# Spreading the sample rows of B and C over the partitions with matmuls into PSUM in place of a round trip through DRAM

**Trace summary.** The page is one execution under the profiler, slowest core; times in us unless marked ns, Lnnn a source line. Parts: engine busy times, 40 slices in busy tenths (PEclk is TensorE's granted clock), DMA queues, the critical chain, the costliest instruction groups (busy, mean ns, idle before and its releaser), DMA issues. The chain is left out here.

```text
span 1682.7 us, 22705 instructions
## 1 busy us (share of the span) xinstructions
PE 1466.7 (87%) x7930; PEld 1141.0 (68%) x7930; DVE 716.1 (43%) x1824; ACT 525.8 (31%) x946; POOL 110.0 (7%) x150
## 2 busy tenths in 40 slices
PE   6989999999987898989989999997784888888497
PEld 3867777788775786877767757765452666666285
DVE  2047766776676001002641651461643444455312
ACT  4234244434441101022332332343441343333102
POOL 0022112111220000000000001001000000000000
PEclk7999999999998998999999999998686899899788
DMA  5075555555462440242052033104006455552211
GB/s 171 4 226 178 162 168 179 178 169 160 160 197 78 139 111 1 76 102 61 26 115 75 26 70 93 50 0 123 28 1 138 132 152 157 141 139 77 62 51 51
DMA packets 143784, 177.87 MB, mean 106 GB/s; under 512 B 46852, under 2 KB 108732, under 8 KB 143500
## 3 DMA queue, kind: packets, MB, share of 16 engines
q1 hardware_dynamic: 132120, 136.26, 28.4%
q0 software_dynamic: 11584, 40.57, 8.6%
HBM read 156.80 MB, written 24.39 MB: 108 GB/s over the span
## 5 line engine op out<-in xcount | busy, mean ns | idle before, releaser
L273 PE MATMUL psum<-arena 128*128 128x260 f32 x1536 | 348.8, 384 | 8.1 <-DMA arena<-in_ssd_w_in 8.1
L1517 PE MATMUL psum<-arena 128*128 128x260 f32 x1408 | 329.6, 390 | 3.2 <-PEq L191 2.4
L273 PEld LDWEIGHTS psum<-arena 128*128 128x128 f32 x1536 | 287.8, 190 | 55.5 <-DMA arena<-in_ssd_w_in 8.5
L1517 PEld LDWEIGHTS psum<-arena 128*128 128x128 f32 x1408 | 265.1, 192 | 59.1 <-issue 14.2
L326 PE MATMUL psum<-arena 128*128 128x128 f32 (+9 forms) x1372 | 203.0, 292 | 111.5 <-DVE arena L1809 23.3
L326 PEld LDWEIGHTS psum<-arena 128*128 128x128 f32 (+9 forms) x1372 | 157.6, 150 | 166.3 <-issue 76.5
L1075 PE MATMUL psum<-arena 128*128 128x260 f32 x656 | 151.0, 395 | 6.7 <-PEq L598 4.8
L1075 PEld LDWEIGHTS psum<-arena 128*128 128x128 f32 x656 | 128.9, 197 | 28.4 <-issue 7.5
L1212 PE MATMUL psum<-arena 128*128 128x252 f32 x512 | 123.3, 402 | 5.3 <-ACT arena L1207 5.3
L1212 PEld LDWEIGHTS psum<-arena 128*128 128x128 f32 x512 | 103.2, 204 | 22.1 <-issue 4.6
L1733 ACT ACTIVATE arena<-arena 128x128 f32<-128x128 f32 (+3 forms) x128 | 71.9, 562 | 134.3 <-DVE arena L1826 129.6
(11 more groups left out here) (261 smaller groups left out, 1510.8 us busy)
## 6 DMA issues: line engine op xcount, KB each, us to landing
arena<-in_cache_kv SPq DMA_DIRECT2D x125, 256.0 KB, 4.7
arena<-in_ssd_w_in SPq DMA_DIRECT2D x16, 1024.0 KB, 5.4
arena<-in_nsa_w_in SPq DMA_DIRECT2D x16, 1024.0 KB, 5.1
arena<-scr_rows POOLq DMA_DIRECT2D x16, 520.0 KB
arena<-in_ssd_w_in SPq DMA_DIRECT2D x16, 512.0 KB
arena<-scr_rows POOLq DMA_DIRECT2D x8, 1024.0 KB, 6.4
arena<-in_state_ssm POOLq DMA_DIRECT2D x16, 512.0 KB, 5.7
arena<-scr_bc SPq DMA_DIRECT2D x16, 512.0 KB, 4.7
```

The lines of the kernel that those rows point to most:

```text
L273: mm = nc.tensor.matmul(psum[:, b + h, 0:HALF], w[:, k, n % 2 * P:(n % 2 + 1) * P], xn[:, k, h * HALF:(h + 1) * HALF], start=(k == 0), sto ...
L1517: mm = nc.tensor.matmul(psum[:, pair + h, 0:HALF], w[:, k, at * P:(at + 1) * P], xn[:, k, h * HALF:(h + 1) * HALF], start=(k == 0), stop=( ...
```

**Starting point.**

| | before |
|---|---|
| median of 3 runs | 1688.11 us (1684.58 to 1695.89) |
| the profiled execution, its own time | 1684.58 us |
| span of its profile | 1682.7 us |
| granted TensorE clock, mean | 0.928 of full speed |
| busy: TensorE matmul, weight load | 1466.7 us (87%), 1141.0 us (68%) |
| busy: VectorE, ScalarE, GpSimd | 716.1 us (43%), 525.8 us (31%), 110.0 us (7%) |
| read back from scr_bc | 16 transfers of 512 KB, 4.7 us each from issue to landing |

**Reference program.**

```python
h_new = exp(dt * a) * h0 + (x * dt)[:, None] * b[None, :]     # b: 128 values of a group of 4 heads
y     = (h_new * c[None, :]).sum(-1) + d_skip * x             # c: 128 values of the same group
```

**Change tried.** The buffers in DRAM and the two transfers of each turn go. Selector constants (`samp`, 8 rows x 8 x 128, read at the start where a spare stretch of the constants' tile lay unread; `head` is loaded too and not used here) go to TensorE as weights of 8 matmuls a turn: each spreads one sample's 256 values of b and c over the 128 partitions of PSUM banks 4 and 5, four samples at a time. VectorE reads them there. The second four matmuls wait until VectorE is done with the first four. On VectorE the two passes now stand ahead of `differences` and `product`, and the taps have other places. The transposes that bring the samples' b and c to 8 partitions stand after the state matmuls in place of ahead of projection 2.

```diff
@@ SyncE @@
-            def spread_rows(g):
-                sp.wait_ge(sbc_out.sem, sbc_out.at(g, 1))
-                sp.dma_start(scr_bc[bass.ds(g, 1)].rearrange("o b n -> (o b) n"), bcs[0:NB, :]).then_inc(st_bc, 16)
-                sp.wait_ge(st_bc, g * 16 + 16)
-                for r in range(2):
-                    sp.dma_start(bc_rows[r].rearrange("p b s n -> p (b s n)"),
-                                 bass.AP(scr_bc.tensor, g * (NB * 2 * SN) + r * 1024, [[0, P], [1, 1024]])).then_inc(ld_row[r], 16)
-
...
-                spread_rows(i - 1)
@@ TensorE @@
                 nxt(1, 1)
+                nxt(2, 0)
+
+                pe.wait_ge(tok_out.sem, tok_out.at(i, 1))
                 pe.wait_ge(bc_out.sem, bc_out.at(i, 1))
                 pe.wait_ge(tokx_done.sem, tokx_done.at(i, 1))
-                tr(psum[0:NB, 6, 0:P], act_[:, 2, SEQ:T], P)
-                tr(psum[0:NB, 6, P:256], act_[:, 3, SEQ:T], P).then_inc(sbc_full.sem, 1)
-                nxt(2, 0)
-
-                pe.wait_ge(tok_out.sem, tok_out.at(i, 1))
                 for c in range(NCH):
                     mm = nc.tensor.matmul(psum[:, 4 + c // 2, (c % 2) * 256:(c % 2) * 256 + 256], btok[:, c, :],
                                           xdte[:, c, :], start=True, stop=True)
                 mm.then_inc(state_full.sem, 1)
+
+                tr(psum[0:NB, 6, 0:P], act_[:, 2, SEQ:T], P)
+                tr(psum[0:NB, 6, P:256], act_[:, 3, SEQ:T], P).then_inc(sbc_full.sem, 1)
                 nxt(2, 1)
...
                 mm.then_inc(yoff_full.sem, 1)
 
-                nxt(3, 0)
-                nxt(3, 1)
+                for r in range(2):
+                    if r:
+                        pe.wait_ge(row_used.sem, row_used.at(i, 1))
+                    for b in range(4):
+                        mm = nc.tensor.matmul(psum[:, 4 + b // 2, (b % 2) * 256:(b % 2) * 256 + 256],
+                                              const("samp", NB)[:, (4 * r + b) * P:(4 * r + b + 1) * P], bcs[0:NB, :],
+                                              start=True, stop=True)
+                    mm.then_inc(row_full.sem, 1)
+                    nxt(3, r)
...
+                pe.wait_ge(row_used.sem, row_used.at(i, 2))
                 tr(psum[:, 5, 0:P], hT[:, NCH - 1, 0:P], P)
@@ VectorE @@
                 s.post(ins, yoff_used)
 
-                def differences(h):
...
-                dve.wait_ge(cbm_done.sem, cbm_done.at(i, 1))
-                tap(0)
-                for h in range(4):
-                    differences(h)
-                product(0)
-                product(1)
-                tap(1)
-                product(2)
-                product(3)
-
                 for r in range(2):
                     b0 = 4 * r
-                    dve.wait_ge(ld_row[r], i * 16 + 16)
+                    dve.wait_ge(row_full.sem, row_full.at(i, r + 1))
+                    rows4 = psum[:, 4:6, :].rearrange("p k (b s n) -> p (k b) s n", b=2, s=2)
                     tmp = stmp.rearrange("p (b q n) -> p b q n", b=4, q=2)
                     for q in range(2):
-                        ins = nc.vector.tensor_tensor(tmp[:, :, q, :], bc_rows[r][:, :, 0, :],
+                        ins = nc.vector.tensor_tensor(tmp[:, :, q, :], rows4[:, :, 0, :],
                                                       xdtT[:, q, SEQ + b0:SEQ + b0 + 4].unsqueeze(2)
                                                       .to_broadcast([P, 4, SN]), ALU.mult)
...
-                        ins = nc.vector.tensor_tensor(tmp[:, :, q, :], sst[:, b0:b0 + 4, q, :], bc_rows[r][:, :, 1, :],
+                        ins = nc.vector.tensor_tensor(tmp[:, :, q, :], sst[:, b0:b0 + 4, q, :], rows4[:, :, 1, :],
                                                       ALU.mult)
                     s.link(ins, row_used)
                     s.link(nc.vector.tensor_reduce(ysmp[:, b0:b0 + 4, :], tmp, AX.X, ALU.add))
-                    if r == 0:
-                        tap(2)
+                    tap(r)
+
+                def differences(h):
...
+                dve.wait_ge(cbm_done.sem, cbm_done.at(i, 1))
+                for h in range(4):
+                    differences(h)
+                product(0)
+                product(1)
+                tap(2)
+                product(2)
+                product(3)
```

More of the change, by code:

```diff
@@ L65 @@
 for _name, _w in (("ident", P), ("ones", P), ("swap", P), ("group", NH), ("overlap", NSEL), ("order", 14),
-                  ("causal", P), ("last", P), ("pair", 2 * P), ("spare", 4 * P + NB * P)):
+                  ("causal", P), ("last", P), ("head", 4 * P), ("pair", 2 * P), ("samp", NB * P)):
     CA[_name] = (_n, _n + _w)
@@ L94, in constants @@
     put("last", np.repeat((i == P - 1)[:, None], P, 1))
+    put("head", np.repeat(np.eye(4), P, 1))
     put("pair", np.stack([(np.arange(4)[:, None] == 2 * hp + i[None, :] // 64) for hp in range(2)], 1).reshape(4, -1))
+    put("samp", np.repeat(np.eye(NB), P, 1))
     put("group", np.kron(np.eye(G), np.ones((R, R))))
@@ L208, in _build @@
     scr_o = nc.dram_tensor("scr_o", [NB, NH, 3 * G * DH], F32).ap()
-    scr_bc = nc.dram_tensor("scr_bc", [SG, NB, 2 * SN], F32).ap()
     ca = take(CA_W)
@@ L378, in _ @@
             weights_x(sp, 0)
-            sp.dma_start(ca[:, 256:CA["spare"][0]], io["const_a"][:, 256:CA["spare"][0]]).then_inc(ld_const, 16)
+            sp.dma_start(ca[:, 256:], io["const_a"][:, 256:]).then_inc(ld_const, 16)
             weights_bc(sp, 0)
@@ L560, in _build @@
     stmp = take(1024)
-    bc_rows = [block.rearrange("p (b s n) -> p b s n", b=4, s=2)
-               for block in (ca[:, CA["spare"][0]:CA["spare"][0] + 1024], take(1024))]
     ysmp = take(NB * 2).rearrange("p (b q) -> p b q", b=NB)
@@ L580, in _build @@
         sig("seg_done", 4), sig("dec_ready", 4), sig("mt_done", 4), sig("mt_used", 2))
-    sbc_full, sbc_out, row_used = sig("sbc_full"), sig("sbc_out"), sig("row_used", 2)
-    st_bc, ld_row = sem("st_bc"), [sem("ld_row0"), sem("ld_row1")]
+    sbc_full, sbc_out, row_full, row_used = sig("sbc_full"), sig("sbc_out"), sig("row_full", 2), sig("row_used", 2)
     sdec_done, sst_done = sig("sdec_done"), sig("sst_done")
@@ L600, in _ @@
         def _(sp):
-            def spread_rows(g):
-                sp.wait_ge(sbc_out.sem, sbc_out.at(g, 1))
-                sp.dma_start(scr_bc[bass.ds(g, 1)].rearrange("o b n -> (o b) n"), bcs[0:NB, :]).then_inc(st_bc, 16)
-                sp.wait_ge(st_bc, g * 16 + 16)
-                for r in range(2):
-                    sp.dma_start(bc_rows[r].rearrange("p b s n -> p (b s n)"),
-                                 bass.AP(scr_bc.tensor, g * (NB * 2 * SN) + r * 1024, [[0, P], [1, 1024]])).then_inc(ld_row[r], 16)
-            def weights(i):
+            with sp.Fori(0, SG - 1) as i:
+                sp.wait_ge(tile_full.sem, tile_full.at(i, 2))
+                weights_x(sp, i + 1)
                 sp.wait_ge(tile_full.sem, tile_full.at(i, 4))
@@ L616, in weights @@
                 keep_window(sp, i)
[L618 to L623, removed]
-                spread_rows(i - 1)
-                weights(i)
-            spread_rows(SG - 2)
             sp.wait_ge(tile_full.sem, SG * 6 - 2)
@@ L633, in _ @@
             sp.dma_start(o1_rooms[1], io["ssd_w_out"][0].rearrange("(k p) n -> p k n", p=P)[:, :, 256:512]).then_inc(o1_ld[1], 16)
-            spread_rows(SG - 1)
             keep_window(sp, NB - 1)
@@ L974, in turn @@
                 s.post(ins, yoff_used)
+                for r in range(2):
+                    b0 = 4 * r
+                    dve.wait_ge(row_full.sem, row_full.at(i, r + 1))
+                    rows4 = psum[:, 4:6, :].rearrange("p k (b s n) -> p (k b) s n", b=2, s=2)
+                    tmp = stmp.rearrange("p (b q n) -> p b q n", b=4, q=2)
+                    for q in range(2):
+                        ins = nc.vector.tensor_tensor(tmp[:, :, q, :], rows4[:, :, 0, :],
+                                                      xdtT[:, q, SEQ + b0:SEQ + b0 + 4].unsqueeze(2)
+                                                      .to_broadcast([P, 4, SN]), ALU.mult)
+                    s.link(ins)
+                    if r == 0:
+                        dve.wait_ge(sdec_done.sem, sdec_done.at(i, 1))
+                    s.link(nc.vector.tensor_tensor(sst[:, b0:b0 + 4], sst[:, b0:b0 + 4], tmp, ALU.add),
+                           sst_done if r else None)
+                    for q in range(2):
+                        ins = nc.vector.tensor_tensor(tmp[:, :, q, :], sst[:, b0:b0 + 4, q, :], rows4[:, :, 1, :],
+                                                      ALU.mult)
+                    s.link(ins, row_used)
+                    s.link(nc.vector.tensor_reduce(ysmp[:, b0:b0 + 4, :], tmp, AX.X, ALU.add))
+                    tap(r)
                 def differences(h):
@@ L992, in turn @@
                 product(1)
-                tap(1)
+                tap(2)
                 product(2)
                 product(3)
```

(12 more changed lines are left out.)

**After the run.** New time over old: 1.0161, so slower.

The changed kernel took 1715.62 us (median of 4 runs, 1709.99 to 1724.42) where the kernel before took 1688.35 us beside it (4 runs): a ratio of 1.0161, 95% interval 1.0118 to 1.0203, so it is slower by some 27 us.

What follows compares the result with a forecast made beforehand. TensorE was taken to set the pace in the state-space turns, waiting for VectorE's products. 43 - 18 + 3 = 28 us, taken as 26 for small waits that go, gave 1714 us, 8 times in 10 between 1701 and 1725.

Steps and rivals of the forecast that it cites:

- The path from y_off to `within(0)`: TensorE, each state-space turn: `within` starts 6.2 us later than the 251.7 of before, 43 us over turns 0 to 6.
- TensorE's two waits: Ahead of `within`: some 0.4 us for VectorE to release the PSUM bank, and 1.9 us for the products.
- VectorE's chain: Rows in PSUM at 239.5, two passes with a tap 12.4 us, tap, differences and products 6.0 us: ready at 257.9.
- TensorE's own work: After y_off ends at 237.6: 14.2 us projection, 3.8 us new matmuls, some 0.4 us bank wait; TensorE arrives at 256.0.
- 3.8 us of matmuls: Eight added 256-column matmuls on TensorE per turn, priced from four state matmuls of that width taking 1.89 us.
- The waits for the squares and the logarithm: Waits for squares (17.3 us, including the 7.1 us tail) and logarithm (8.1 us) should go: 18 us given back.
- The gated output: VectorE has no pass left when `within` ends, so this output comes some 3 us earlier against TensorE.
- The small waits for the scaled x: Some of these small waits go too, lowering the sum from 28 to 26 us.
- The last turn: TensorE has slack there, but VectorE's chain grows by its waits for the matmuls: about 3 us longer.
- The other side: Strongest case for not slower: VectorE keeps ahead, only 3.8 us a turn stay; 11 us, 1699 us; within 1%, chance 0.22.
- The round trip through DRAM: Per turn one is removed, 8 KB out and two 512 KB broadcasts back; no TensorE wait shows it.

Runs made afterwards that it cites:

- first profile: The first profiled execution of the changed kernel itself, nothing further altered: span 1702.1 us, against 1682.7 us for the kernel before; its timed runs took 1715.62 us.
- second profile: The changed kernel run and profiled again, unaltered, beside the kernel before: profiled span 1719.1 us, timed 1716.64 us, ratio 1.0138.
- five altered kernels: VectorE's order alone 1724.66 us; products between the changed kernel's passes 1706.11; its matmuls cut to two 1711.46; matmuls with old order 1692.87; order with unread matmuls 1707.76.

**Why the prediction was right.**

The forecast was 1714 us (1701 to 1725), slower; the kernel took 1715.62 us, 1.0161 of the kernel before (1.0118 to 1.0203). The main cause is VectorE's new order: it does both sample passes ahead of the differences and products that `within(0)` on TensorE needs. With the order alone, the rows still through DRAM and no new matmul, the kernel took 1724.66 us beside 1687.29 us before; with the matmuls alone and VectorE's order of before it took 1692.87 us.

- **The path from y_off to `within(0)`.** In each of the stage's eight turns `within(0)` is the first group of matmuls on TensorE that needs VectorE's products; y_off is the group whose end VectorE waits for ahead of the passes. From one to the other it was to become 6.2 us longer a turn; it became 6.3 us longer (from 15.6 to 21.9 us). TensorE's two waits in it, for a PSUM bank and for the products, were forecast as 0.4 and 1.9 us and were 0.25 and 1.70 us.
- **What sets it.** The forecast compared VectorE's chain with TensorE's own work and took the later one, VectorE's; that held. As a sum, 3.8 us of matmuls and some 2 us of waiting hold too, but they hide that the matmuls fill a wait. The start of `within(0)` came 20.9 us after that of y_off with VectorE's order alone and no new matmul, 20.9 us with eight matmuls a turn added whose results nobody reads, and 20.9 us with two of the eight in the changed kernel; it came 21.9 us after it in the changed kernel, where VectorE waits 0.91 us for the first rows. With the order alone TensorE waited 5.3 us a turn for the products; with the eight unread matmuls it waited 1.05 us, and the kernel was 17 us quicker (1707.76 us) for some 30 us more matmuls. Leaving out six of the eight matmuls of the changed kernel moved it from 1716 to 1711 us, inside the scatter. And in three turns of the first profile of the changed kernel TensorE's clock fell and its work took 1.7 us longer: the 21.9 us stayed as they were.
- **What is given back.** The waits for the squares and the logarithm, which ScalarE computes for the norm at the turn's end, were to give 18 us in turns 0 to 6. Those for the squares went in all seven (10.2 us); of the 8.1 us for the logarithm 2.6 stayed, at the head of the last turn: 15.7 us. The gated output did come ahead of TensorE, as forecast: VectorE now waits 3.1 us for `within(1)`, and the group sums on TensorE wait for nothing.
- **The small waits for the scaled x.** They were to go and give 2 us. The two in the first turns of the stage went (3.4 us). But the sum has no term for the loop's end: where VectorE stands still for 7 us at a loop branch, TensorE's transposes of the scaled x wait 2.0 to 2.3 us for VectorE's first instruction behind it, twice in the second profile of the changed kernel and in those of the five altered kernels, and not in its first profile. Here the forecast missed, by some 4 us.
- **The last turn.** Forecast 3 us longer, it was 3.1 us longer in the first profile (35.25 us from y_off to the output projection, 32.18 before), and 8.0 us in the second, where a granted clock of 0.50 followed a wait of 3.3 us ahead of y_off, and the spreading matmuls took 3.78 us in place of 1.99. The forecast had no term for the clock.
- **The other side.** It was said that with VectorE ahead of TensorE only the 3.8 us would stay, and the time be 1699 us. VectorE is not ahead in the changed kernel, but where the products were left in front, and the matmuls moved to where nothing waits for them, it came out so, and better: 1692.87 us, a turn longer by 0.9 us.

Stretch by stretch, in us more than in the trace before:

| | forecast | first profile | second profile |
|---|---|---|---|
| ahead of the first y_off | 0 | 2.7 | 1.7 |
| y_off to `within(0)`, turns 0 to 6 | 43 | 43.8 | 43.9 |
| `within(0)` to the next y_off, seven times | -20 | -23.8 | -20.0 |
| last turn, from y_off | 3 | 3.1 | 8.0 |
| behind the stage | 0 | -6.4 | 2.9 |
| whole span | 26 | 19.4 | 36.4 |

So the largest term was right, and for the reason that the forecast gave. That the whole was hit to 1 us (27 against 26) owes something to luck. Of the 23.8 us given back in the first profile, only 19.1 are waits that went (15.7 and 3.4); the rest is in no wait that the profile shows. In the second, the loop's two ends and the clock in the last turn add what the forecast left out. And two executions of the same kernel lie 17 us apart, on either side of the forecast.

The round trip through DRAM that the change removes was on no path: 7.7 MB less were moved, and neither TensorE nor VectorE had waited for them. Even with the passes put first and the rows still through DRAM, VectorE found them there when it came.

**What to carry to other kernels.**

Price a move on a second engine by the chain from its first input to what the bottleneck engine waits for, and compare that with what the bottleneck does meanwhile: the later of the two counts, not the sum, and work that fills a wait is nearly free (here eight unread matmuls, 3.8 us a turn, in a wait of 5.3 us). When a transfer that nobody waited for is replaced by work on the busiest engine, put that work, and the readers of its results, behind what the busiest engine needs next: the same matmuls cost 6 us with VectorE's old order, and the new order with them 27 us. And a wait of a few us of TensorE can cost more than itself, as the matmuls behind it may run at the lower clock (here 5.3 us of waiting and 1.6 us behind it).

**What the runs showed of the hardware.**

- **The clock falls behind a wait, and not only there.** With VectorE's order alone, after 5.2 us without a matmul the granted clock was 0.51 (1.2 GHz) for the next 1.9 us and 0.83 in the 4.5 us behind them, and then 1.00 (2.4 GHz) again; 16 `within` records took 1.98 us and then 1.09. In the changed kernel it stayed at 1.00 after a wait of 1.70 us. With two of its eight matmuls, after waits of 2.98 us, it fell in one turn and not in another of the same execution. The Trainium skill, page "TensorE: Matmul & The Clock Gate", section "Part 1: The HAM clock gate", says that the lower level is the default and that activity releases it; behind the wait of 5.2 us the trace agrees, with 1.98 against 1.09 us. But in three turns of the first profile of the changed kernel the clock fell to 0.50 for some 3 us where no gap of TensorE in the 20 us ahead was longer than 0.25 us, and 48 records of projection took 12.48 us in place of 10.80; in the second profile it fell in none of those turns. What brought it down there no run shows.
- **A loop's end on VectorE.** At the two ends of its loop of turns VectorE stood still for 3.0 to 3.4 us in the trace before, 4.7 us in the first profile of the changed kernel, and 6.5 to 7.1 us in the six others, with nothing in the profile that it waited for. TensorE's transposes wait for the instruction behind it; in those six they waited 2.0 to 2.3 us each time, in the two others not. The gaps go with the transfers under way: the core's DMA engines were busy for 0.04 and 0.07 of the two gaps before, and for the whole of them (shares of 1.02 to 1.14 by the profile) in the seven other profiles. The Trainium skill, page "Runtime: NRT & Kernel Launch", section "Instruction fetch mechanics", says that a taken branch can force a fetch of instructions by DMA before work goes on; that the gap here is such a fetch, that the other transfers lengthen it, and why it was 4.7 us in one execution of the changed kernel and 7.0 us in another, no run here shows.
- **Rows in PSUM cost VectorE no more than rows in SBUF**: two multiplications of 128x512 took 1.29 us from either. A matmul with 8 rows of weights took as long as one with 128 (1.99 and 1.89 us for eight records of 256 columns).
